# Two-layer decoder trunk on one core: layer norm sums by trees, one key product and one value product moved among the stages, softmax order

**Profile.** The page is one execution under the profiler, slowest core; times in us unless marked ns, Lnnn a source line. Parts: engine busy times, 40 slices in busy tenths (PEclk is TensorE's granted clock), DMA queues, the critical chain, the costliest instruction groups (busy, mean ns, idle before and its releaser), DMA issues.

```text
span 949.9 us, 12802 instructions
## 1 busy us (share of the span) xinstructions
PE 831.5 (88%) x5174; PEld 514.6 (54%) x5174; DVE 325.1 (34%) x797; ACT 184.6 (19%) x445; POOL 36.9 (4%) x69
## 2 busy tenths in 40 slices
PE   6999999999999798668869899999998986887777
PEld 5888545687455375244425456558746553443332
DVE  2999983112141112022212237210305221222024
ACT  4301013212122101011003426421312110100112
POOL 3200000000000000000000005400000000000000
PEclk9999999999999999899889999999999998988999
DMA  9896343543547999999999560254333799999994
GB/s 311 225 356 216 126 137 134 199 155 131 202 191 299 413 412 419 423 419 424 421 414 389 175 221 1 107 228 176 117 145 137 285 422 422 421 421 421 423 421 176
DMA packets 75413, 264.37 MB, mean 278 GB/s; under 512 B 9134, under 2 KB 34736, under 8 KB 50780
## 3 DMA queue, kind: packets, MB, share of 16 engines
q1 hardware_dynamic: 75134, 262.91, 71.7%
q10 hardware_dynamic: 222, 0.68, 0.2%
HBM read 262.53 MB, written 1.05 MB: 277 GB/s over the span
## 4 chain that ended last, share of the span: by engine, by line
PE 64%; DMA 28%; DVE 4%; ACT 1%; issue 1%; POOL 1%; SPq 1%; POOLq 0%; ACTq 0%; DVEq 0%
PE bank L1664 17%; DMA ring<-in_moe_w_up_dram 14%; DMA ring<-in_moe_w_down_dram 13%; PE bank L1652 10%; PE bank L1875 7%; PE bank L1699 6%; PE bank L1910 4%; PE bank L1855 3%; PE bank L1921 2%; PE bank L2030 2%; PE bank L1764 2%; PE bank L2003 1%; PE bank L1843 1%; PE bank L1741 1%; PE bank L2051 1%; PE bank L1636 1%
## 5 line engine op out<-in xcount | busy, mean ns | idle before, releaser
L1875 PE MATMUL bank<-ring,scratch 128*32 128x256 f32 x1840 | 135.6, 415 | 46.1 <-DMA ring<-in_moe_w_up_dram 38.8
L1875 PEld LDWEIGHTS bank<-ring,scratch 128*32 128x32 f32 x1840 | 66.8, 119 | 111.7 <-DMA ring<-in_moe_w_up_dram 52.5
L1664 PE MATMUL bank<-ring,hT 128*128 128x512 f32 x256 | 110.6, 593 | 0.0
L1910 PE MATMUL bank<-ring,scratch 128*32 128x512 f32 x512 | 68.0, 679 | 38.0 <-DMA ring<-in_moe_w_down_dram 28.8
L1236 DVE SCALAR_TENSOR_TENSOR scratch<-scratch,prmT 128x256 f32<-128x256 f32 x232 | 97.5, 505 | 0.0
L861 ACT ACTIVATE scratch<-bank 128x512 f32<-128x512 f32 (+3 forms) x82 | 42.9, 524 | 198.3 <-PE bank L1910 95.5
L1664 PEld LDWEIGHTS bank<-ring,hT 128*128 128x128 f32 x256 | 48.6, 190 | 59.6 <-issue 58.8
L1441 DVE TENSOR_TENSOR scratch<-scratch,bank 128x256 f32<-128x256 f32 x16 | 6.7, 422 | 195.6 <-ACT scratch L1017 140.8
L1855 PEld LDWEIGHTS bank<-scratch,xhat 128*128 128x128 f32 x512 | 60.5, 196 | 7.4 <-issue 6.2
L1855 PE MATMUL bank<-scratch,xhat 128*128 128x128 f32 x512 | 62.4, 281 | 1.1 <-DVE rt L1387 1.1
L1910 PEld LDWEIGHTS bank<-ring,scratch 128*32 128x32 f32 x512 | 19.2, 122 | 75.4 <-issue 68.7
(11 more groups left out here) (221 smaller groups left out, 878.6 us busy)
## 6 DMA issues: line engine op xcount, KB each, us to landing
ring<-in_moe_w_down_dram SPq DMA_DIRECT2D x64, 1024.0 KB, 17.3
ring<-in_moe_w_gate_dram SPq DMA_DIRECT2D x59, 1024.0 KB, 15.0
ring<-in_moe_w_up_dram SPq DMA_DIRECT2D x56, 1024.0 KB, 18.9
ring<-in_xa_wkv_dram SPq DMA_DIRECT2D x16, 1024.0 KB, 13.2
ring<-in_conv_w_in_dram SPq DMA_DIRECT2D x8, 1024.0 KB, 9.9
ring<-in_xa_wq_dram SPq DMA_DIRECT2D x8, 1024.0 KB, 7.0
ring<-in_xa_wo_dram SPq DMA_DIRECT2D x8, 1024.0 KB, 5.9
ring<-in_conv_w_out_dram SPq DMA_DIRECT2D x4, 1024.0 KB, 6.3
```

What stands on the lines that cost most here:

```text
L1664: ins = mm(b[:, :], lhsT=src[:, k, t * P:(t + 1) * P], rhs=unit(u0 + k // 4, 4, HALF)[:, k % 4, :], start=(k == 0), stop=(k == KD - 1))
L1875: ins = mm(b[e * SLOTS:(e + 1) * SLOTS, half * FF:(half + 1) * FF], lhsT=xg[:, k, q * QUAD + e, :], rhs=w[e][:, k, :], start=(half == k == ...
L1910: ins = mm(bs[f][e * SLOTS:(e + 1) * SLOTS, :], lhsT=hmidT[:, c, e * SLOTS:(e + 1) * SLOTS], rhs=w[e][:, c, f * HALF:(f + 1) * HALF], star ...
```

**Old kernel.**

- time, median of 3: 955.03 us (954.47 to 955.77)
- the profiled execution: its time, its span: 951.66 us, 949.9 us
- PE busy: 831.5 us (88%)
- PE weight loads busy: 514.6 us (54%)
- DVE busy: 325.1 us (34%)
- ACT busy: 184.6 us (19%)
- DMA moved: 264.37 MB, mean 278 GB/s
- chain that ended last: PE 64%, DMA 28%, DVE 4%

**Reference program.**

```python
for i in range(DEPTH):                       # DEPTH = 2
    hn = rms_norm(h, norm_mix[i])
    h = h + (conformer_conv(hn, ...) if i % 2 == 0 else mla(hn, ...))
    h = h + mem_cross_attention(rms_norm(h, norm_xa[i]), rms_norm(mem, norm_mem[i]),
                                xa_wq[i], xa_wkv[i], xa_wo[i])
    h = h + hierarchical_moe(rms_norm(h, norm_ffn[i]), ...)
return rms_norm(h, final_norm)

def conformer_conv(h, w_in, b_in, w_dw, b_dw, ln_g, ln_b, w_out, b_out):
    a, gate = jnp.split(h @ w_in + b_in, 2, axis=-1)
    u = causal_depthwise_conv(a * sigmoid(gate), w_dw) + b_dw      # 31 taps
    return jax.nn.silu(layer_norm(u, ln_g, ln_b)) @ w_out + b_out

def mem_cross_attention(h, mem_n, wq, wkv, wo):                    # 4 heads of 256
    q = (h @ wq).reshape(b, s, XA_HEADS, XA_HEAD_DIM)
    k, v = jnp.split(mem_n @ wkv, 2, axis=-1)
    p = jax.nn.softmax(einsum("bshd,bmhd->bhsm", q, k) / math.sqrt(XA_HEAD_DIM))
    return einsum("bhsm,bmhd->bshd", p, v).reshape(b, s, D_MODEL) @ wo

for e in range(N_EXPERTS):                                         # hierarchical_moe
    he = jax.nn.silu(xt @ w_gate[e]) * (xt @ w_up[e])
    y = y + combine[:, e:e + 1] * (he @ w_down[e])
```

**Change tried.** The two sums of the layer norm become trees of additions in place of one strided reduction each, and the square root's table is loaded ahead. Key 2 moves to the second turn of the experts, with key 1; the second half of the values (two products) moves to the third turn; key 0 stays in the first turn; key 3 moves behind the router's logits. These turns are written out for layer 0 in place of a loop. In both layers the softmax's normalisation of head hd-1 stands right behind the maximum of head hd. Ten products of the identity stand ahead of the first transposes. Two of the buffers outside the ring wait for an earlier tile. The diff, cut to its core:

```diff
@@ -215,21 +215,23 @@
 
-    LATE_KEYS = 2
+    LATE_KEYS = 3
     U_XK0 = N_CIN
     U_XV1 = [U_XK0 + N_KV]
-    U_XK1_2 = U_XV1[0] + 2
-    U_COUT = U_XK1_2 + 1
+    U_COUT = U_XV1[0] + 2
     U_XQ0 = U_COUT + N_COUT
-    U_XK1_3 = U_XQ0 + N_XQ
-    U_XO0 = U_XK1_3 + 1
-    U_XV1.append(U_XO0 + N_XO)
-    U_MOE0 = U_XV1[1] + 2
+    U_XO0 = U_XQ0 + N_XQ
+    U_XK1_3 = U_XO0 + N_XO
+    U_MOE0 = U_XK1_3 + 1
+    HOMES, UP_HOMES = (5, 8), QUAD
+
+    LATE = ([("key", 0)], [("key", 1), ("key", 2)], [("value", 0), ("value", 1)])
+    LATE_UNITS = (1, 2, 2)
+    U_LATE = [U_MOE0 + len(FIRST_UNITS) - HOMES[0] + 3 * EG * (k + 1) + sum(LATE_UNITS[:k]) for k in range(3)]
+    U_XK = [[U_XK0 + j for j in range(4)], [U_LATE[0], U_LATE[1], U_LATE[1] + 1, U_XK1_3]]
+    U_XV1.append(U_LATE[2])
     U_XV = [[U_XK0 + 4, U_XK0 + 6], U_XV1]
-    HOMES, UP_HOMES = (5, 8), QUAD
-    U_LATE = U_MOE0 + len(FIRST_UNITS) - HOMES[0] + 3 * EG
-    U_XK = [[U_XK0 + j for j in range(4)], [U_LATE, U_LATE + 1, U_XK1_2, U_XK1_3]]
-    U_DOWN = U_MOE0 + 3 * E - HOMES[0] + LATE_KEYS
+    U_DOWN = U_MOE0 + 3 * E - HOMES[0] + sum(LATE_UNITS)
     U_UQ = U_DOWN + N_MLA_DOWN
...
@@ -676,19 +676,16 @@
             values(1, 0)
-            by_channel(U_XK[1][2], A["xa_wkv"][1], 256 * 2)
             for f in range(NH):
                 k_by_p(U_COUT + 2 * f, A["conv_w_out"][0], f)
 
             def cross(l):
                 for j in range(4):
                     by_channel(U_XQ[l] + j, A["xa_wq"][l], 256 * j)
-                if l == 0:
-                    by_channel(U_XK[1][3], A["xa_wkv"][1], 256 * 3)
                 for f in range(NH):
                     k_by_p(U_XO[l] + 2 * f, A["xa_wo"][l], f)
                 if l == 0:
-                    values(1, 1)
+                    by_channel(U_XK[1][3], A["xa_wkv"][1], 256 * 3)
 
...
@@ -727,15 +733,22 @@
                         continue
+                    if what[0] == "value":
+                        assert s.unit0 + i == U_XV[1][1]
+                        values(1, 1)
+                        in_two = 1
+                        continue
                     slot_free(s.unit0 + i)
                     load_expert(s, what, group, s.unit0 + i)
 
             def sweep(s, repeat=None):
 
 
-                n1, first = len(FIRST_UNITS) - len(s.homes) + s.late, s.unit0
+                n1, first = len(FIRST_UNITS) - len(s.homes) + sum(s.late), s.unit0
                 if repeat is None:
                     first_sweep(s)
+                    if s.written == TURNS - 1:
+                        return
                 else:
...
@@ -948,6 +961,7 @@
                                      ACT.Square).then_inc(squared, 1)
+            load_table(ACT.Sqrt)
             values(1, 0, 1)
@@ -955,7 +969,6 @@
                                      scale=conv_of[:, j, R_LNG:R_LNG + 1]).then_inc(swished, 1)
-            keys(1, 2)
 
@@ -978,8 +991,6 @@
                     evac(ins, f"xs{l}_{hd}")
-                if l == 0:
-                    keys(1, 3)
                 for hd in range(XH):
@@ -988,8 +999,6 @@
                 rms(i, h[:, 0, :], 0, xhat[:, 0, :])
-                if l == 0:
-                    values(1, 1, 0)
                 gained(f"nf{l}", R_FFN + l)
@@ -998,7 +1007,7 @@
                 if l == 0:
-                    values(1, 1, 1)
+                    keys(1, 3)
 
@@ -1042,16 +1051,22 @@
                 if pl.part == "turn" and isinstance(pl.turn, int) and pl.s.late:
-                    for j in range(LATE_KEYS):
-                        act.wait_ge(late_filled, j + 1)
-                        copy(xkT[1][:, 2 * j:2 * j + 2, :], banks[LATE_BANK][:, :].rearrange("p (a b) -> p a b", a=2)).then_inc(late_kept, 1)
+                    b = banks[LATE_BANK]
+                    for kind, j in LATE[pl.turn]:
+                        if kind == "key":
+                            act.wait_ge(late_filled, j + 1)
+                            copy(xkT[1][:, 2 * j:2 * j + 2, :], b[:, :].rearrange("p (a b) -> p a b", a=2)).then_inc(late_kept, 1)
+                        else:
+                            act.wait_ge(late_filled, LATE_KEYS + j + 1)
+                            copy(xv[1][:, j, HALF:], b[:, :]).then_inc(late_kept, 1)
 
             def sweep(s, repeat=None):
                 run_part(Place(s, "prologue", repeat=repeat))
-                if repeat is None:
-                    run_part(Place(s, "turn", 0, repeat))
-                with act.Fori(0 if s.more else 1, TURNS - 1) as turn:
-                    run_part(Place(s, "turn", turn, repeat))
+                for k in range(s.written):
+                    run_part(Place(s, "turn", k, repeat))
+                if s.written < TURNS - 1:
+                    with act.Fori(s.written, TURNS - 1) as turn:
+                        run_part(Place(s, "turn", turn, repeat))
                 run_part(Place(s, "epilogue", repeat=repeat))
@@ -1244,7 +1259,10 @@
             dve.wait_ge(conv_ready, KD)
-            v.tensor_reduce(out=ln_sum, in_=conv.rearrange("p k t -> p t k"), axis=AX.X, op=ALU.add).then_inc(summed, 1)
+            half, quarter = KD // 2, KD // 4
+            step(v.tensor_tensor(conv_sq[:, 0:half, :], conv[:, 0:half, :], conv[:, half:KD, :], ALU.add))
+            step(v.tensor_tensor(conv_sq[:, 0:quarter, :], conv_sq[:, 0:quarter, :], conv_sq[:, quarter:half, :], ALU.add))
+            v.tensor_tensor(ln_sum, conv_sq[:, 0, :], conv_sq[:, 1, :], ALU.add).then_inc(summed, 1)
             b = wait_filled(dve, "mu")
@@ -1252,8 +1270,13 @@
             evac(ins, "mu")
-            dve.wait_ge(squared, 2)
-            v.tensor_reduce(out=ln_sum, in_=conv_sq.rearrange("p k t -> p t k"), axis=AX.X, op=ALU.add).then_inc(summed, 1)
+            for q in range(2):
+                dve.wait_ge(squared, q + 1)
+                c = half * q
+                step(v.tensor_tensor(conv_sq[:, c:c + quarter, :], conv_sq[:, c:c + quarter, :],
+                                     conv_sq[:, c + quarter:c + half, :], ALU.add))
+            step(v.tensor_tensor(conv_sq[:, 0:quarter, :], conv_sq[:, 0:quarter, :], conv_sq[:, half:half + quarter, :], ALU.add))
+            v.tensor_tensor(ln_sum, conv_sq[:, 0, :], conv_sq[:, 1, :], ALU.add).then_inc(summed, 1)
             wait_evac(dve, "var")
@@ -1304,17 +1327,24 @@
                     evac(v.tensor_copy(xqT[:, 2 * j:2 * j + 2, :], b[:, :].rearrange("p (a b) -> p a b", a=2)), f"xq{l}_{j}")
-                for hd in range(XH):
+                def top(hd):
                     b = wait_filled(dve, f"xs{l}_{hd}")
                     mx = stat[:, 32 + 2 * hd:34 + 2 * hd]
                     step(v.tensor_reduce(out=mx, in_=b[:, :].rearrange("p (t m) -> p t m", t=TT), axis=AX.X, op=ALU.max))
                     v.scalar_tensor_tensor(out=mx, in0=mx, scalar=-1.0, in1=scaled, op0=ALU.mult, op1=ALU.mult).then_inc(x_max_ready, 1)
-                for hd in range(XH):
+
+                def share(hd):
                     wait_evac(dve, f"xs{l}_{hd}")
                     su = stat[:, 40 + 2 * hd:42 + 2 * hd]
                     step(v.reciprocal(su, su))
                     v.tensor_tensor(xprob[:, hd, :, :], xprob[:, hd, :, :],
                                     su.unsqueeze(2).to_broadcast([P, TT, NMEM]), ALU.mult).then_inc(x_prob_ready, 1)
+
+                top(0)
+                for hd in range(1, XH):
+                    top(hd)
+                    share(hd - 1)
+                share(XH - 1)
                 for hd in range(XH):
...
@@ -1682,6 +1713,8 @@
             prm_bank = open_bank(pe, "prm")
+            for _ in range(10):
+                mm(prm_bank[:, 0:P], lhsT=ident[:, :], rhs=ident[:, :], start=True, stop=True)
             turn_rows("n0", xhat, 0, between=lambda: turn_parameters(prm_bank))
@@ -1830,9 +1859,22 @@
 
+                def late_value(t):
+                    b = banks[LATE_BANK]
+                    if t == 0:
+                        ready_at(pe, pl, [], ["yd1_1"])
+                    else:
+                        pe.wait_ge(late_kept, LATE_KEYS + t)
+                    for k in range(KD):
+                        if t == 0 and k % 4 == 0:
+                            wait_unit(pe, U_XV[1][1] + k // 4)
+                        ins = mm(b[:, :], lhsT=memT[1][:, k, t * P:(t + 1) * P], rhs=unit(U_XV[1][1] + k // 4, 4, HALF)[:, k % 4, :],
+                                 start=(k == 0), stop=(k == KD - 1))
+                    ins.then_inc(late_filled, 1)
+
                 def late_key(j):
                     b = banks[LATE_BANK]
-                    if j == 0:
+                    if ("key", j) == LATE[pl.turn][0]:
                         ready_at(pe, pl, [], ["yd1_1"])
@@ -1914,8 +1956,12 @@
                     for f in range(NH):
-                        if q and first_turn and s.late:
-                            late_key(f)
+                        if q and written and s.late and f < len(LATE[pl.turn]):
```

(47 more changed lines are left out.)

27 lines of the change are left out of this document (16 added, 11 removed).

**Effect.** New time over old: 0.9968, so close to no change.

| | before | after |
|---|---|---|
| median time, 20 runs each, taken together | 952.77 us | 949.95 us |
| ratio to before, 95% interval | | 0.9968 (0.9954 to 0.9982) |
| the profiled execution: its time, its span | 951.66 us, 949.9 us | 949.98 us, 948.2 us |
| PE busy | 831.5 us | 834.1 us |
| DVE busy | 325.1 us | 322.2 us |

By that ratio the change makes the kernel 3.0 us faster (1.7 to 4.4; the two medians are 2.8 us apart), a third of the 9 us that were predicted. The time itself, 949.95 us, lies inside the range of 940 to 951, because the kernel before took 952.77 us in these runs and not the 955.03 us that the forecast counted from; the gain is what has to be explained.

The account below looks back on a forecast made before the run. TensorE was taken to bound the kernel before the first expert stage, weight transfers inside it. Terms of -16 ahead, +8.5 in the experts and -1.5 in layer 1 gave -9 us: 946 us, range 940 to 951.

Parts of the forecast that it names:

- three places where TensorE waits for another engine: Layer norm's end and both layers' softmax: waits that keys 2 and 3 hid or that should nearly vanish; minus 2.5, 6.5, 1.5 us.
- the terms that were forecast at 16: Ahead of the experts: layer norm minus 2.5, layer 0's softmax minus 6.5, values minus 7; experts start 16 us earlier.
- Where the limits lie: TensorE is the limit before the first expert stage; inside it the weight transfers are, at 398 and 420 GB/s.
- The cost inside the experts: Layer 0's experts: three more 1.05 MB units at 420 GB/s, plus 7.5 us, and 1 us for products not fitting idle time.
- The layer norm: Product behind the layer norm, whose end key 2 hid: at about 147 us in place of 150, minus 2.5 us.
- Key 3 and the softmax in layer 0: Key 3 leaves between scores and probabilities; the interleaved order mostly finishes the softmax in time: minus 6.5 us.
- The softmax in layer 1: Layer 1: the wait of 1.9 us for the probabilities should nearly vanish, minus 1.5 us.
- The values' 7 us ahead of the router: The value product at 258.19 us hid nothing, so moving it gains its full time: minus 7 us.
- The ten first products: Warming products at the kernel's start: said to change nothing that the prediction counts.
- The strongest way to the other side: Experts: late products stand in TensorE's chain in full, 21 us for 7.5, about 958.5 us; chance of slower 0.06.

**Why the gain was a third of the predicted one.**

The main cause: most of what the moves took off ahead of the experts came back inside them, 11.0 us where 8.5 were forecast. And three places where TensorE waits for another engine (the layer norm's end and the softmax of either layer), counted as gains of 10.5 us, gave 5.4. Ahead of the experts the path shortened by 14.5 us in the pair of profiles (first gather at 266.09 in place of 280.58 us), 1.9 of them at the start, which was not counted, and 12.6 by the terms that were forecast at 16. The stage of layer 0's experts then took 239.1 us in place of 228.1. With the moves alone undone, the kernel stood at 1.0003 (0.9985 to 1.0020) of the one before, against 0.9968 (0.9954 to 0.9982) with them: they are worth about 3 us net, and the rest of the change nothing measurable by itself.

In the pair of profiles 7.4 of the 9 us are missing: 2.5 in the experts' stage, 1.3 at the layer norm, 1.1 at layer 0's softmax, 2.7 at layer 1's, 1.6 in the routing and behind the experts, 0.1 at the values, less the 1.9 at the start. So two steps of the prediction failed: the cost of the moved units inside the experts, and the gain at the three waits, where the forecast put the clock behind an idle stretch, and the next link behind a wait, at nothing. The clock stands behind 3.5 us of it in the profile: 29.2 us in place of 27.5 for the convolution output, 19.4 in place of 17.7 for layer 1's softmax.

Point by point:

- **Where the limits lie: right.** The prediction had TensorE as the limit ahead of the experts, and transfers inside them. From 300 to 420 us the DMA share was 0.99 and 1.01 before, 1.02 after the change. With 26 of the 32 added matmuls left out and all transfers kept, the stage shortened by 1.1 of its 11 additional us, though TensorE's other work then ran slower; with the three moved transfers cut from 1 MB to 128 KB and all products kept, by 5.2.
- **The cost inside the experts, 8.5 us forecast, 11.0 measured: this term was too small.** Two things were missed. The first: the key and value units do not move at the 420 GB/s of expert weights. Where two keys were on their way the traffic was 384 GB/s for 12 us, with the value units 406, at a DMA share of 1.05 and 1.03, so by an estimate from these rows two keys cost about 1.1 us more than their bytes (12 us times 38 of 422), one of them moved here, and the value pair about 0.5: 8.5 us for the three units instead of 7.5. With the transfers kept and most of the products left out the stage was 9.9 us longer than before the change, so some 1.4 us more stand beside them. In 20 us around a key, whose rows are 1 KB, the trace counts 1,152 packets under 2 KB, and in 20 us of expert weights, in the kernel before, 128. The Trainium skill, DMA: Bandwidth & Descriptors, section Why small descriptors are slow, says that each packet carries a fixed overhead; the lower rate at a full share agrees, and no run here changed the packet size alone. The second: TensorE is a close second limit. Once the transfers were small, leaving out the products as well gave another 3.2 us (stage 234.0 to 230.8). Of the 11 us both together gave back 8.3; about 0.9 more is what the small transfers still carried (0.39 MB at 420 GB/s), and 1.8 us stay unexplained, in a kernel whose TensorE was still busy for 5.8 us more in the stage than before the change.
- **The layer norm, 2.5 us forecast, 1.2 us measured: the start was right, the clock was not in the sum.** The forecast put the convolution output, the product behind the layer norm, at 147 us in place of 150. It began at 145.10 us, 3.0 us sooner against the point before it, which is the 147 less the 1.9 us of the start. But key 2 had also kept TensorE busy. Without it the engine idled for 4.45 us, the granted clock fell to 0.53 in the next 3 us, which is the lower of its levels, 1.2 GHz, most of the time, and three products took 2.82 us. By the Trainium skill, TensorE: Matmul & The Clock Gate, section What's actually happening, the throttled state is the default and activity releases it; this trace agrees. From its first product to the next transposes the output took 29.2 us in place of 27.5. With extra products, whose result nothing reads, in the gap the clock stayed at 1.00 and it took 27.5 us again, while ACT's swish took 4.04 us in both kernels: the clock, not ACT, is the cause of these 1.7 us. In all six profiles with the gap unfilled the output took 29.1 to 30.2 us. The end time did not follow: with this gap and the one in the softmax filled the kernel stood at 0.9971 of the one before, against 0.9968 with neither.
- **Key 3 and the softmax in layer 0, 6.5 us forecast, 5.4 measured: this term was too large.** The forecast had the product taken away and the softmax mostly finished in time. I had looked at when the probabilities are ready, not at the next link: ACT copies the first turned probabilities only after its last exponential. TensorE waits 1.92 us for that copy; in the kernel before, with key 3 in between, it waited 0.39.
- **The softmax in layer 1, 1.5 us faster forecast, 1.2 us slower measured: the sign was wrong.** The wait of 1.9 us, forecast to vanish, moved from DVE to ACT's copy and kept its length. The same link of ACT's order leaves 0.5 us of gain (17.7 in place of 18.2 us, seen in two profiles where the clock stayed up). In the changed kernel's profile the granted clock behind that wait was 0.57, eight products took 3.61 us in place of 1.97, and the stretch took 19.4 us. With the old order of maxima and normalisations put back it took 18.2 us. How often the clock falls there I can't say: it did in four of the six profiles with the new order and no filled gap, the changed kernel's among them.
- **The values' 7 us ahead of the router: right** (6.9). **Routing: 0.9 us were given back**, where the forecast had nothing; small waits for DVE stand there (1.02 us ahead of the router's product in place of 0.40, 0.83 ahead of the first gather in place of 0.26). Behind the experts another 0.7 us were lost, and no run shows why.
- **The ten first products were counted at nothing; the start came 1.9 us sooner in this pair.** Without them the first 32 convolution products took 9.22 us against 7.14, and the experts began 1.7 us later. But in seven profiles with them the 32 took 7.1 to 9.2 us, and the next block began between 22.15 and 24.33 us, so their share of the 1.9 us is open.

In the pair of profiles the terms add up: -1.9 at the start, -1.2, -5.4, -6.9, +0.9, +11.0, +0.7 behind the experts and +1.2 in layer 1 give -1.6 of the 1.7 us. The measured 3.0 us (1.7 to 4.4) come from the ratio over all executions, so these terms hold for the pair and not one by one for the median.

The strongest way to the other side that the prediction named, products in full in TensorE's chain, did not come: the stage grew by 11 us and not by 21, and with most of the products left out it was still 9.9 us longer than before.

**What to carry to other kernels.**

Work moved out of one stage's limit into another's idle time must be priced by what it brings to the other's limit, and by how much idle time is left once the clock and short waits are counted: here 21 us of products with 3.1 MB of weights cost 11 us in a stage bound by transfers. A product that hides a wait also keeps TensorE's clock up; when it is taken away, price the first products behind the gap at half the clock. Filling the gap gave that time back in the profile, and nothing in the median, so try it before relying on it. Where an order is changed to end a wait sooner, follow the chain one link further, here to the copy that stands behind the last exponential on ACT.

**What the runs showed of the hardware.**

- Behind an idle 4.45 us of TensorE the granted clock was 0.53 over the next 3 us, and 1.00 when six extra products (4.03 us) filled the gap. Behind a wait of 1.92 us in layer 1 it fell to 0.57 or 0.58 over the next 4 us in four profiles and stayed at full speed in two others with the same code there.
- In 12 us in which two transfers in rows of 1 KB were on their way, among expert weights, the traffic was 384 GB/s at a DMA share of 1.05. Expert weights alone ran at 420 GB/s and 1.01. No run changed the length of the rows alone.
- Some 3 us that filled gaps gained in two places of the profile did not show in the end time (ratio 0.9971 against 0.9968). This is not explained.
